# Prompt mixer: the next group's normed tiles are scaled, transposed and copied at the end of a group instead of in its middle

## The diff under test

For every group but the last of a layer, the two scalings move from the mixA steps behind the convolution to the two empty steps behind the gates' steps (those of the `RKT` fills); the four half-tile transposes move from behind the `RO` and `RM` fills to behind the second `RKT` fill, the `RE` fill and the two `RVV` fills; the four copies move to the same steps. No instruction is added or removed, and the buffers are the same.

```diff
--- before.py
+++ after.py
@@ -599,9 +599,7 @@
                         ins = e.matmul(ps[:, hh * GW:(hh + 1) * GW], lhsT=Win[:, k, o:o + 128], rhs=hx[:, k, :],
                                        start=k == 0, stop=k == 7)
                 ins.then_inc(s_rfull, 1)
-                if g + 1 < NG:
-                    pe_mixN(e, l, g + 1, 0, (c,))
-                else:
+                if g == NG - 1:
                     pe_transpose(e, l * N_PER + N_MIXS, R, (c,))
                 yield
             for j in range(GT):
@@ -624,8 +622,6 @@
                         ins = e.matmul(ps[:, o:o + 128], lhsT=vtok[:, j, h * 128:(h + 1) * 128], rhs=WsT[:, h, :],
                                        start=False, stop=hh == 1 and j == GT - 1)
                 ins.then_inc(s_rfull, 1)
-                if g + 1 < NG:
-                    pe_mixN(e, l, g + 1, 1, (c,))
                 yield
             for r, w in ((RQ, wq), (RK, wk)):
                 for c in range(2):
@@ -642,6 +638,8 @@
                 for h in range(4):
                     ins = e.matmul(ps[:, h * 128:(h + 1) * 128], lhsT=caT[p][:, h, sl], rhs=wk[:, h, :], start=True, stop=True)
                 ins.then_inc(s_rfull, 1)
+                if g + 1 < NG and j == 1:
+                    pe_mixN(e, l, g + 1, 0, (0,))
                 yield
             ps = fill(RE)
             e.wait_ge(s_g, 9 * (G + 1))
@@ -653,6 +651,8 @@
             for j in range(GT):
                 ins = e.transpose(ps[:, 24 + j * 4:28 + j * 4], G3[0:4, j * 128:(j + 1) * 128], identf[0:4, 0:4])
             ins.then_inc(s_rfull, 1)
+            if g + 1 < NG:
+                pe_mixN(e, l, g + 1, 0, (1,))
             yield
             for j in range(GT):
                 sl = slice(j * 128, (j + 1) * 128)
@@ -661,6 +661,8 @@
                 for h in range(4):
                     ins = e.matmul(ps[:, h * 128:(h + 1) * 128], lhsT=xmb[:, h, sl], rhs=wv[:, h, :], start=True, stop=True)
                 ins.then_inc(s_rfull, 1)
+                if g + 1 < NG:
+                    pe_mixN(e, l, g + 1, 1, (j,))
                 yield
 
         def pe_mixB(e, l, g):
@@ -801,11 +803,7 @@
                 ps = full(RO + c)
                 e.activation(out=sigo[p][:, 2 * c:2 * c + 2, :], in_=ps.rearrange("p (a x) -> p a x", a=2), func=AF.Tanh,
                              scale=0.5).then_inc(freed(RO + c), 1)
-                if g + 1 < NG:
-                    if g >= 2 and c == 0:
-                        e.wait_ge(s_op, 4 * (G - 1))
-                    act_mixN(e, l, g + 1, 0, (c,))
-                else:
+                if g == NG - 1:
                     if c == 0:
                         e.wait_ge(SPOOL.sem, SPOOL.at(l, "hz"))
                     act_copy_out(e, l * N_PER + N_MIXS, hTs[:, :, 0:R], R, (c,))
@@ -815,8 +813,6 @@
                     act_smp_in(e, l)
                 yield
             for c in range(2):
-                if g + 1 < NG:
-                    act_mixN(e, l, g + 1, 1, (c,))
                 if c == 1:
                     e.wait_ge(s_g, 9 * G + 1)
                     e.activation(out=G2, in_=G2, func=AF.Exp, scale=-1.0).then_inc(s_ga, 1)
@@ -832,12 +828,20 @@
             for j in range(GT):
                 ps = full(RKT + j)
                 e.activation(out=Ktok[p][:, j, :], in_=ps, func=AF.Copy, scale=KS).then_inc(freed(RKT + j), 1)
+                if g + 1 < NG and j == 1:
+                    if g >= 2:
+                        e.wait_ge(s_op, 4 * (G - 1))
+                    act_mixN(e, l, g + 1, 0, (0,))
                 yield
             ps = full(RE)
             e.activation(out=Em[:, p, 0:3, :], in_=ps[:, 0:24].rearrange("p (q x) -> p q x", q=3), func=AF.Exp)
             e.activation(out=Em[:, p, 3, :], in_=ps[:, 24:32], func=AF.Exp, scale=-1.0).then_inc(freed(RE), 1)
+            if g + 1 < NG:
+                act_mixN(e, l, g + 1, 0, (1,))
             yield
             for j in range(GT):
+                if g + 1 < NG:
+                    act_mixN(e, l, g + 1, 1, (j,))
                 yield
 
         def act_mixB(e, l, g):
@@ -924,9 +928,7 @@
             conv(1)
             yield
             for j in range(GT):
-                if g + 1 < NG:
-                    dve_mixN(e, l, g + 1, j)
-                elif j == 0:
+                if g == NG - 1 and j == 0:
                     dve_scale(e, l * N_PER + N_MIXS, xS[:, :], R)
                 yield
             for j in range(GT):
@@ -959,7 +961,9 @@
             e.tensor_tensor(out=Gd[:], in0=G2[:, 127:GW:128].unsqueeze(1).to_broadcast([4, 4, GT]),
                             in1=identf[0:4, 0:4].unsqueeze(2).to_broadcast([4, 4, GT]), op=ALU.mult).then_inc(s_g, 1)
             yield
-            for r in range(2):
+            for j in range(GT):
+                if g + 1 < NG:
+                    dve_mixN(e, l, g + 1, j)
                 yield
             yield
             for j in range(GT):
```

## What the kernel has to compute

```python
def _layer(x, ...):                      # x: (B, S, 1024)
    h = _rmsnorm(x, g_mix)               # row by row
    proj = h @ w_in                      # 2056 columns: gMLP u and v, mLSTM x and output gate, input and forget gates
    z_gm, xm, o_pre, ig_pre, fg_pre = jnp.split(proj, [c0, c1, c2, c3], axis=-1)
    y_gm, v_gm = _chunk_gmlp(z_gm, ...)  # chunks of 128 positions
    conv_act = silu(_causal_conv(xm, ...))
    q, k, v = heads(conv_act) @ wq, heads(conv_act) @ wk, heads(xm) @ wv
    hc, C, n, m = _mlstm(q, k, v, ig, lf, C0, n0, m0)   # state carried from chunk to chunk
    y_ml = sigmoid(o_pre) * (_rmsnorm(hc, ...) + ml_skip * conv_act)
    x = x + concat([y_gm, y_ml], axis=-1) @ w_out
    # then cross attention and the feed-forward block
```

## Baseline

| | |
|---|---|
| median of 3 runs | 2420.32 us (2308.29, 2420.32, 2432.01) |
| profiled execution, its own time | 2315.48 us |
| its span, slowest core | 2313.8 us |
| busy: PE, DVE, ACT, POOL | 84%, 46%, 39%, 27% |
| mean granted TensorE clock, slowest core | 0.919 of full speed |
| 1370 to 1420 us (mixer, layer 1): PE, DVE, ACT, POOL busy | 44.81, 39.12, 35.70, 17.37 of 50 us |
| granted clock there | 0.93 |

### One profiled run, no edit

One profiled execution on the slowest core, in us unless ns is written; L12 is line 12 of the kernel. 1 busy time (PEld: TensorE's weight loads), 2 busy tenths in 40 slices (PEclk: granted clock), 3 DMA queues, 4 the chain that ended last, 5 costly groups with the idle time before them and its releaser, 6 DMA issues.

```text
span 2313.8 us, 38020 instructions; the slowest of 8 cores (2285.9 to 2313.8 us)
## 1 busy us (share of the span) xinstructions
PE 1952.5 (84%) x12578; PEld 1048.3 (45%) x12578; DVE 1074.8 (46%) x2500; ACT 910.4 (39%) x2030; POOL 634.5 (27%) x918
## 2 busy tenths in 40 slices
PE   3698984467899999999989888674689999999998
PEld 2465652223345454545446565432244454545453
DVE  2478774338744212121247787642595613030306
ACT  2557652345545121211136665523465530203033
POOL 3234331001116242323412333300011241515052
PEclk9799986788999999999998998887799999999999
DMA  9300027849586040301530000675777611212103
GB/s 208 73 2 1 2 45 130 164 134 285 191 211 95 6 64 10 61 13 19 75 52 1 1 1 2 110 145 130 241 239 203 158 36 27 47 23 51 19 1 147
DMA packets 120778, 198.16 MB, mean 86 GB/s; under 512 B 11110, under 2 KB 73510, under 8 KB 120588
## 3 DMA queue, kind: packets, MB, share of 16 engines
q0 software_dynamic: 49120, 63.74, 18.3%
q1 hardware_dynamic: 69164, 127.79, 17.6%
q10 hardware_dynamic: 2304, 4.20, 0.8%
HBM read 237.54 MB, written 22.04 MB: 112 GB/s over the span
## 4 chain that ended last, share of the span: by engine, by line
PE 60%; DVE 14%; DMA 11%; issue 7%; ACT 4%; POOL 2%; another core or an unknown queue 1%; ACTq 1%; DVEq 0%; SPq 0%; POOLq 0%
PE PS L2108 20%; PE PS L2093 19%; PE PS L726 5%; DVE KV L1964 3%; DMA C_s<-C0a 2%; DVE hn L504 2%; DMA qb<-hqd 2%; PE PS L1706 2%; PE PS L579 2%; DMA KV<-cv 2%; DMA Win<-w_in 2%; PE PS L1680 2%; DMA C_s<-C0b 2%; ACT hct L851 1%; PE PS L1782 1%
## 5 line engine op out<-in xcount | busy, mean ns | idle before, releaser
L2164 DVE TENSOR_TENSOR xP<-PS,xP 128x512 f32<-128x512 f32 x256 | 177.0, 691 | 679.3 <-PE PS L2108 679.1
L2108 PE MATMUL PS<-Wdn,aT 128*128 128x512 bf16 (+1 forms) x2176 | 471.7, 379 | 14.8 <-POOL aT L2216 14.8
L2093 PE MATMUL PS<-hfT,Wup 128*128 128x416 bf16 (+1 forms) x2560 | 455.4, 339 | 1.8 <-ACT hfT L2069 1.8
L2128 ACT ACTIVATE rl<-PS 128x416 f32<-128x416 f32 (+1 forms) x320 | 164.6, 514 | 638.9 <-PE PS L2093 636.5
L2093 PEld LDWEIGHTS PS<-hfT,Wup 128*128 128x128 bf16 x2560 | 249.6, 98 | 197.7 <-issue 7.7
L2108 PEld LDWEIGHTS PS<-Wdn,aT 128*128 128x128 bf16 (+1 forms) x2176 | 210.7, 97 | 275.0 <-issue 21.1
L2216 POOL TENSOR_TENSOR aT<-rl 128x416 bf16<-128x416 f32 (+1 forms) x320 | 286.4, 896 | 161.2 <-ACT rl L2128 161.0
L726 PE MATMUL PS<-Wout,hT 128*128 128x512 bf16 x512 | 146.2, 439 | 0.0
L496 POOL TENSOR_SCALAR nsta<-nsta 128x1 f32<-128x1 f32 (+1 forms) x66 | 16.9, 256 | 423.2 <-ACT sqj L491 257.0
L579 PE MATMUL PS<-hT,Win 128*128 128x256 bf16 x1024 | 125.1, 280 | 8.4 <-ACT cacc L776 5.8
L514 PE MATMUL PS<-identb,hn 128*128 128x128 bf16 (+1 forms) x576 | 59.0, 228 | 82.0 <-DVE hn L504 44.7
(11 more groups left out here) (326 smaller groups left out, 2750.2 us busy)
## 6 DMA issues: line engine op xcount, KB each, us to landing
KV<-ck SPq DMA_DIRECT2D x32, 1024.0 KB, 8.3
KV<-cv SPq DMA_DIRECT2D x32, 1024.0 KB, 7.0
qb<-hqd SPq DMA_DIRECT2D x32, 512.0 KB, 5.6
Wup<-w_up POOLq DMA_DIRECT2D x16, 1024.0 KB, 10.4
Wdn<-w_down POOLq DMA_DIRECT2D x16, 1024.0 KB, 16.8
xP<-xp SPq DMA_DIRECT2D x8, 1024.0 KB, 17.9
Win<-w_in POOLq DMA_DIRECT2D x8, 1024.0 KB, 30.9
y_p<-yo SPq DMA_DIRECT2D x16, 512.0 KB, 2.6
```

What stands on the lines that cost most here:

```text
L2093: ins = e.matmul(ps[:, 0:t1 - t0], lhsT=Wup[:, c % 3, kk, fc * 128:(fc + 1) * 128], rhs=hfT[:, kk, t0:t1], start=kk == 0, stop=kk == 7)
L2108: ins = e.matmul(ps[0:rows, :], lhsT=aT[:, fc, j * 128:j * 128 + rows], rhs=Wdn[(2 * fq + fc // 4) % 3][:, fc % 4, hf * 512:(hf + 1) * 512 ...
L2128: e.activation(out=rl[:, q % 2, 0:t1 - t0], in_=PS[:, i % 6, 0:t1 - t0], func=AF.Relu).then_inc(s_ff[i % 6], 1)
L2164: e.tensor_tensor(out=xv, in0=PS[0:ffn_rows(j), i % 6, :], in1=xv, op=ALU.add).then_inc(s_ff[i % 6], 1)
```

## Expected

The prompt mixer was taken as bound by TensorE, its gaps being waits for the mLSTM state chain. Terms of 1.8 + 1.56 + 0.4 - 1.7 gave about 2 us a group, 28 us, taken as 20 on 2315: 2335 us, range about 2295 to 2365.

## Timing with the edit

The edit cost 1.3% of the run time.

| | kernel before | changed kernel |
|---|---|---|
| profiled execution, its own time | 2315.48 us | 2338.28 us |
| undisturbed runs, lowest | 2306.38 us | 2337.23 us |
| median of all runs of that comparison | 2364.31 us (4 runs) | 2356.57 us (4 runs) |
| ratio to the kernel before | | 1.0128, 95% interval 1.0094 to 1.0161 |

In some runs of either kernel one die runs at a lower clock and stretches the time, by a different amount from run to run; that is why the medians stand the other way round than the ratio, which leaves such runs out. The changed kernel is slower by 1.28%, about 30 us on 2308 us.

A forecast was written before the change was run, and what follows sets the result against it.

The forecast's parts named there:

- The wait for the scaled tile: End of a group: TensorE's transpose waits for VectorE's first scaling, queued behind adding the second output projection; some 1.8 us.
- The gain in the middle: Middle of a group: the 0.96 us masked-scores wait goes and two 0.39 us transposes leave TensorE's path; about 1.7 us gained.
- The other two transposes: Middle of a group, in the shadow of the chain ending in the 1.76 us scaled-numerator wait: removing them earns nothing.
- The rest of the end of a group: End of a group, beside the new tile wait: four transposes, 1.56 us, plus another 0.4 us before the next group's first fill.
- The sum: Per group: 1.8 + 1.56 + 0.4 - 1.7, about 2 us lost; 28 us in all, taken as 20 us.
- the term for the copies: Next group's first fill follows the last 0.60 us copy with only the score fill between; put at another 0.4 us.
- some of it should be absorbed: Whole kernel: VectorE's later chain is freer, so the 28 us loss was taken as 20 us.
- The base: The profiled execution's 2315 us, to which the forecast added 20 us to reach 2335 us.
- The ways to the other side: First output projection faster, about 2295 us, or slower pace after the new wait, about 2365 us; no chances given.
- A faster first output projection after a shorter gap: Middle of a group: TensorE keeps its faster pace, gaining 1.7 us a group and cancelling the new wait; about 2295 us.
- A slower pace after the new wait: End of a group: TensorE runs slower behind the new wait, costing as much again; about 2365 us.

## Afterwards

### Why the forecast had the right mechanism and mis-sized its terms

**The cause.** The kernel is slower by 1.28% because four half-tile transposes, which used to fill time in which TensorE was waiting anyway, now stand in a stretch in which it never waited, and with them the waits for what they need. Per group TensorE now waits 1.80 us for the scaled tile, which VectorE starts only behind the addition of output projection 1, 0.62 us ahead of the first half of the second tile and 0.63 us ahead of the next group's first fill, both for ScalarE's copies. The end of a group grew by 2.23 + 2.18 = 4.41 us, its middle shrank by 1.53 us, two other stretches by 0.21 us each: 2.42 us more in a group of 37.07 us. With the first scaling put ahead of that addition the ratio was 1.0049 instead of 1.0128, and with two half tiles moved ahead of the fills that had followed them as well it was 1.0009 (0.9990 to 1.0028): with the first wait cut down to 0.43 us, the second gone and the third at 0.37 us, the loss is gone.

**The wait for the scaled tile: right.** The forecast added 1.28 us of scaling to the end of the addition and came to a wait of 1.8 us for TensorE; the trace has 1.80 us, in every one of the groups shown and on average over 48. That the engines' order is fixed made it possible to read this from the old timeline.

**The gain in the middle: right, and a little too large.** The forecast took 1.7 us, of which 0.96 us for the wait for the masked scores and 0.78 us for two transposes that leave TensorE's path once the scalings are gone. It was 1.53 us: the wait was 0.92 us on average over 48 groups, and the two transposes took 0.6 us of TensorE's time, not 0.78. The order matters, though: with the scalings put back in the middle, and the transposes left at the end, that stretch took 5.01 us, as the 5.02 us of the kernel before. As long as the scalings stood there, VectorE's queue set the moment of the masked scores, and TensorE without the transposes only waited longer, 1.41 us in the group shown. The other two transposes had been called shadowed, and were (4.59 us before, 4.54 us after). So the kernel before had all four for nothing.

**The rest of the end of a group: too small.** After the wait for the tile the forecast had four transposes at 0.39 us and 0.4 us for one wait for a copy, 1.96 us. It was 2.61 us (the 4.41 us less the 1.80). A merged row of four transposes is 0.39 us long, but the next fill starts 0.22 to 0.33 us after its start while the matmuls run on, so the four took about 1.05 us; some 0.3 us belong to no single row. It is the waits that cost, 1.25 us: two, not one, were there. Ahead of the next group's first fill TensorE waits 0.63 us, and the first half of the second tile also waits 0.62 us, until the second half of the first has been copied. The trace of the kernel before shows the second kind of wait, in the middle of a group:

```profile
1391.08 0.38 PE L514 MATMUL PS<-identb,hn 128*128 128x128 bf16 x4 [1.10 <-ACT hT L521]
```

There it lay ahead of the longer wait for the scaled numerator and cost nothing; the forecast did not carry it along to the end of the group. The two halves of a tile are two parts of one PSUM bank, and the program orders every transpose behind the copy before it. The Trainium skill, on the page "PSUM — Partial Sum Buffer" in the section "PSUM bank collisions raise a hardware error", says that two engines must not touch one bank in the same partitions at once, whatever bytes they touch, and that semaphores should guard a bank and not an address. The trace of the changed kernel agrees as far as it goes: the copy ends at 1380.42 and the transposes start at 1380.56. By that rule the order of copy and transpose has to stay as long as both halves are in one bank; how long TensorE stands for it depends on what lies in between, and with two half tiles moved ahead of their fills the wait of 0.62 us was gone. A kernel without that order, or with the halves in two banks, was not run.

**The sum: the step that failed is the term for the copies.** The forecast put 0.4 us a group on waiting for copies, and the runs show 1.25 us, so that the end of a group grew by 4.41 us instead of 3.76. The terms gave 2 us a group and 28 us in all; the runs have 2.42 us, 34 us by the traces and 30 us by the timed ratio. The forecast then took 28 down to 20 us, since "some of it should be absorbed", without a row for those 8 us. Its size came out near: the other stretches gave back 0.46 us a group, 6 us in all; 0.17 us of the 0.46 is TensorE's wait at the start of a group for VectorE's product of values and gates (`cV`), which is gone. But with the waits for the copies missing, the loss came out as 20 us where 30 were measured.

The base failed too. The 2335 us were counted from the profiled execution's 2315 us, a loss of 0.9%; the table of before had a median of 2420 us, against which the same number reads as a gain, while the measured change is a loss. A forecast of a change this small is better given as a ratio, or with the base of its number told in its last line. That the undisturbed runs took 2337 and 2338 us, so near to the 2335, is luck: the base lay some 8 us above the undisturbed runs of the kernel before (2306 and 2308 us), and the loss was put 10 us too low.

**The ways to the other side did not come.** A faster first output projection after a shorter gap was to give 1.7 us a group back. The gap did not get shorter: TensorE idles 3.12 us in one piece, where the idle time had been broken by a transpose. The projection took 2.90 us on average over 48 groups, where it had taken 3.04, at a granted clock of 0.56 where it had been 0.54, so most of it still runs at the lower of TensorE's two levels (1.2 of 2.4 GHz). A slower pace after the new wait was to cost as much again: behind the wait of 1.80 us the eight matmuls took 1.89 us, as before, at a granted clock of 1.00.

### What to carry to other kernels

Before work is moved out of a stretch, ask on whose path it lies there: small TensorE jobs that stand where TensorE waits for another engine are free, and become dear in a stretch that is dense. Where all engines go through one fixed order, follow the moved work through each queue: what stands ahead of its producer, what stands behind its consumer, and whether there is something between a write and the copy of it. And take moved pieces apart: here the transposes and copies moved alone gained nothing in the middle and cost 2.39 us a group at the end, and the scalings moved with them gained 1.5 us in the middle and cost another 2.0 us at the end.

### What was not expected of the hardware

An idle time of 1.80 us in an otherwise dense stretch left TensorE's pace as it was: 1.89 us for eight matmuls of 512 columns behind it, at a granted clock of 1.00. The first output projection, which follows an idle time of 3.12 us, four transposes and the query fills, ran in 3.19 us for seven matmuls, at a granted clock of 0.50. What of the engine's work before it makes the difference was not tested. The mean granted clock even rose a little, from 0.919 to 0.925 over the cores of the kernel before to 0.923 to 0.927, with the waits that were added.
